# Head norms with the sums of a group of tiles on one bank, and the row, compression and key stages joined

**Profiler page.** How to read it: one execution, slowest core, us unless ns; L and a number is a source line. 1 busy time by engine, 2 the same in 40 slices (tenths; PEclk the granted TensorE clock), 3 DMA queues, 4 the chain that set the end, 5 groups by cost and what they waited for, 6 DMA issues and landing times. The chain is left out here.

```text
span 3320.9 us, 51244 instructions
## 1 busy us (share of the span) xinstructions
PE 2977.3 (90%) x19604; PEld 2841.8 (86%) x19604; DVE 1506.1 (45%) x3264; ACT 959.4 (29%) x1699; POOL 812.8 (24%) x612
## 2 busy tenths in 40 slices
PE   7979996557999889999999999938879999999998
PEld 6978886247999589999999999817869999999998
DVE  3527772725776434432432433266643441441441
ACT  4214443315554132111111222136633120120111
POOL 1125551502110132122121223252113222222221
PEclk9989998556999889999999999957979999999999
DMA  6224550031000621111111111010011111111112
GB/s 178 68 83 144 147 156 29 1 108 64 1 1 1 254 61 38 44 51 45 44 47 48 50 41 49 21 40 1 1 54 40 51 44 51 45 42 53 39 47 75
DMA packets 270119, 195.93 MB, mean 59 GB/s; under 512 B 56389, under 2 KB 260287, under 8 KB 263408
## 3 DMA queue, kind: packets, MB, share of 16 engines
q1 hardware_dynamic: 262859, 143.19, 15.1%
q0 software_dynamic: 6912, 50.33, 4.3%
q10 hardware_dynamic: 184, 0.20, 0.0%
HBM read 176.64 MB, written 24.42 MB: 61 GB/s over the span
## 5 line engine op out<-in xcount | busy, mean ns | idle before, releaser
L578 PE MATMUL ps<-xf_hi,w_hi 128*128 128x344 f32 x2352 | 756.6, 322 | 9.9 <-POOL w_lo L569 9.9
L580 PE MATMUL ps<-xf_hi,w_lo 128*128 128x344 f32 x2352 | 753.1, 320 | 0.0
L579 PE MATMUL ps<-xf_lo,w_hi 128*128 128x344 f32 x2352 | 752.5, 320 | 0.0
L569 POOL TENSOR_TENSOR w_lo<-w_raw,w_hi 128x1024 fp32r<-128x1024 f32 (+1 forms) x162 | 385.1, 2377 | 1476.6 <-ACT w_hi L565 1476.6
L578 PEld LDWEIGHTS ps<-xf_hi,w_hi 128*128 128x128 f32 x2352 | 443.5, 189 | 11.3 <-issue 11.2
L579 PEld LDWEIGHTS ps<-xf_lo,w_hi 128*128 128x128 f32 x2352 | 443.4, 189 | 0.7 <-issue 0.7
L580 PEld LDWEIGHTS ps<-xf_hi,w_lo 128*128 128x128 f32 x2352 | 443.4, 189 | 0.0
L578 PE MATMUL ps<-hid_hi,w_hi 128*128 128x344 f32 x1056 | 339.4, 321 | 0.0
L580 PE MATMUL ps<-hid_hi,w_lo 128*128 128x344 f32 x1056 | 337.6, 320 | 0.0
L579 PE MATMUL ps<-hid_lo,w_hi 128*128 128x344 f32 x1056 | 336.9, 319 | 0.0
L565 ACT CAST w_hi<-w_raw 128x1024 fp32r<-128x1024 f32 (+1 forms) x162 | 165.6, 1022 | 386.6 <-PE ps L580 384.0
(11 more groups left out here) (542 smaller groups left out, 5544.1 us busy)
## 6 DMA issues: line engine op xcount, KB each, us to landing
w_raw<-in_ffn_w_up_dram SPq DMA_DIRECT2D x44, 512.0 KB, 3.8
w_raw<-in_ffn_w_gate_dram SPq DMA_DIRECT2D x44, 512.0 KB
w_raw<-in_ffn_w_down_dram SPq DMA_DIRECT2D x32, 448.0 KB, 3.6
w_raw<-in_ffn_w_down_dram SPq DMA_DIRECT2D x16, 512.0 KB, 3.8
w_raw<-in_a_w_in_dram SPq DMA_DIRECT2D x14, 512.0 KB, 4.2
w_raw<-in_c_w_in_dram SPq DMA_DIRECT2D x10, 512.0 KB, 4.0
residual<-hT SPq DMA_DIRECT2D x1, 4128.0 KB, 13.2
hT<-residual SPq DMA_DIRECT2D x1, 4128.0 KB, 15.9
```

Of the source, the lines that this page charges most:

```text
L569: pool.tensor_tensor(self.parts.lo[:, slot, 0:kt, :], self.raw[:, slot, 0:kt, :], self.parts.hi[:, slot, 0:kt, :].bitcast(F32), ALU.subtra ...
L578: pe.matmul(psum, w_hi, x_hi, start=(a == 0), stop=False)
L579: pe.matmul(psum, w_hi, x_lo, start=False, stop=False)
L580: ins = pe.matmul(psum, w_lo, x_hi, start=False, stop=(a == kt - 1))
```

**Starting point.**

| what | value |
|---|---|
| median of three runs | 3322.59 us (3320.13 to 3324.73) |
| the profiled execution | 3323.05 us, span 3320.9 us |
| TensorE busy, VectorE, ScalarE, GpSimd | 90%, 45%, 29%, 24% of the span |
| dense product of 344 columns in F32R, mean of one | 320 ns |
| 2100 to 2143 us, dense products | TensorE busy 43.0 of 43 us, granted clock 1.00 |
| 584 to 647 us, head norm of the first layer | granted clock 0.58 |
| 683 to 696 us, rows transposed, first layer | TensorE busy 8.35 of 13 us, clock 0.76 |
| 685.2 to 694.5 us, compression weights issued | landing 6.6 us after issue at most |
| 696 to 710 us, row stores issued, first layer | TensorE busy 0.30 of 14 us |
| 710 to 736 us, compression products (64 columns) | TensorE busy 24.89 of 26 us, clock 0.50 |
| 746 to 758 us, split of three keys | VectorE busy 9.37, ScalarE 7.32 of 12 us |
| 2143 to 2207 us, head norm of the second layer | granted clock 0.58 |
| 2207 to 2222 us, rows and their stores, second layer | TensorE busy 4.07 of 15 us |
| 2222 to 2235 us, split of the keys, second layer | TensorE busy 0.00 of 13 us |

**Task.**

```python
def rms_norm(x, g):
    xf = x.astype(jnp.float32)
    y = xf * lax.rsqrt(jnp.mean(xf * xf, axis=-1, keepdims=True) + EPS)
    return (y * g.astype(jnp.float32)).astype(x.dtype)

def compress(rows, pos, w1, w2):
...
    for j in range(r):
        hid = hid + jnp.einsum('bnsgd,sdh->bngh', chunks[:, j:j + nc], w1b[j])
    return jnp.einsum('bngh,hd->bngd', jax.nn.gelu(hid), w2)
...
    q = rms_norm(q.reshape(b, t, A_KV, A_REP, HEAD_DIM), q_gain)
...
    return (q, rms_norm(heads(kc), k_gain), heads(vc), rms_norm(heads(ks), k_gain), heads(vs),
            rms_norm(heads(kw), k_gain), heads(vw), gates, u)
...
    q = rms_norm(q.reshape(b, t, C_KV, C_REP, HEAD_DIM), q_gain)
    k = rms_norm(k.reshape(b, t, C_KV, HEAD_DIM), k_gain)
```

**Change tried.** The head norm of many tiles becomes `stage_head_norms`, which works by groups of 7 or 9 tiles (one chunk of 344 positions of all tiles; in the first layer also one group of four 512-wide tiles). The sums of all tiles of a group go to different partitions of one PSUM bank: 14 or 18 rows, two for each tile. One root and one reciprocal serve the group. The result is split into a high and a low F32R part, and two products with a 0/1 matrix spread each tile's two rows over 128 partitions; VectorE then multiplies tile, gain and spread factor in one instruction. GpSimd only makes the two 0/1 matrices. The norm of the compressed prompt keys stays as it was.

`stage_rows_keys` puts the transposes into rows, the split of the wide keys and, in the first layer, the compression into one block. In the compression the two halves of the partitions alternate from product to product. The stores of rows are issued in the attention block, after its bias loads; in the first layer the window cache loads follow when the stores have landed. `stage_split_keys` is left with the compressed key of the first layer alone.

```diff
+def stage_head_norms(k, groups, gain_col):
+    nc = k.nc
+    most = max(len(tiles) for tiles in groups)
+    rows = 2 * most
+    jobs = [(g, n) for g, tiles in enumerate(groups) for n in range(len(tiles))]
+    first = [jobs.index((g, 0)) for g in range(len(groups))]
+    last = [first[g] + len(groups[g]) for g in range(len(groups))]
+    width = [tiles[0][0].shape[-1] for tiles in groups]
+    with ExitStack() as st:
+        sel = k.sb(st, "head_select", [P, most, rows])
+        rep0 = k.sb(st, "head_repeat", [rows, most, 2, HD])
+        rep = k.sb(st, "head_repeat_r", [rows, most, 2, HD], F32R)
...
+        with nc.Block() as block:
+            @block.gpsimd
+            def _(pool):
+                pool.memset(sel[:, :, :], 0.0).then_inc(s_zero, 1)
+                pool.memset(rep0[:, :, :, :], 0.0).then_inc(s_zero, 1)
+                pool.wait_ge(s_zero, 2)
+                for half in range(2):
+                    part = sel[half * HD:(half + 1) * HD, :, :]
+                    pool.affine_select(out=part, in_=part, compare_op=ALU.not_equal, fill=1.0, base=-half,
+                                       pattern=[[-2, most], [1, rows]], channel_multiplier=0).then_inc(s_sel, 1)
+                pool.affine_select(out=rep0[:, :, :, :], in_=rep0[:, :, :, :], compare_op=ALU.not_equal, fill=1.0, base=0,
+                                   pattern=[[-2, most], [-1, 2], [0, HD]], channel_multiplier=1).then_inc(s_rep0, 1)
+            @block.scalar
+            def _(act):
+                def roots(g):
+                    act.wait_ge(s_sum, last[g])
+                    if g >= 2:
+                        act.wait_ge(s_lo, g - 1)
+                    nr, w = 2 * len(groups[g]), width[g]
+                    act.activation(root[0:nr, g % 2, 0:w], k.ps[0:nr, g % 2, 0:w], ACT.Sqrt, bias=k.eps[0:nr, :],
+                                   scale=1.0 / HD).then_inc(s_root, 1)
+                def high(g):
+                    act.wait_ge(s_rec, g + 1)
+                    if g >= 2:
+                        act.wait_ge(s_out, last[g - 2])
+                    nr, w = 2 * len(groups[g]), width[g]
+                    act.copy(hi[0:nr, g % 2, 0:w], root[0:nr, g % 2, 0:w]).then_inc(s_hi, 1)
+                for j, (g, n) in enumerate(jobs):
+                    if j >= 4:
+                        act.wait_ge(s_sum, j - 3)
+                    act.activation(sq[:, j % 4, 0:width[g]], groups[g][n][0], ACT.Square).then_inc(s_sq, 1)
+                    if g and n == min(3, len(groups[g]) - 1):
+                        roots(g - 1)
+                    if g and n == len(groups[g]) - 1:
+                        high(g - 1)
+                    if g == 0 and n == 0:
+                        act.wait_ge(s_rep0, 1)
+                        act.copy(rep[:, :, :, :], rep0[:, :, :, :]).then_inc(s_rep, 1)
+                roots(len(groups) - 1)
+                high(len(groups) - 1)
+            @block.tensor
+            def _(pe):
+                pe.wait_ge(s_sel, 2)
+                def sums(g):
+                    nr, w = 2 * len(groups[g]), width[g]
+                    if g >= 2:
+                        pe.wait_ge(s_root, g - 1)
+                    for n in range(len(groups[g])):
+                        j = first[g] + n
+                        pe.wait_ge(s_sq, j + 1)
+                        pe.matmul(k.ps[0:nr, g % 2, 0:w], sel[:, n, 0:nr], sq[:, j % 4, 0:w], start=(n == 0),
+                                  stop=(n == len(groups[g]) - 1)).then_inc(s_sum, 1)
+                def spread(g):
+                    nr, w = 2 * len(groups[g]), width[g]
+                    pe.wait_ge(s_rep, 1)
+                    pe.wait_ge(s_lo, g + 1)
+                    for n in range(len(groups[g])):
+                        j = first[g] + n
+                        if j >= 6:
+                            pe.wait_ge(s_done, j - 5)
+                        out = k.ps[:, 2 + j % 6, 0:w]
+                        which = rep[0:nr, n, :, :].rearrange("p a b -> p (a b)")
+                        pe.matmul(out, which, hi[0:nr, g % 2, 0:w], start=True, stop=False)
+                        pe.matmul(out, which, lo[0:nr, g % 2, 0:w], start=False, stop=True).then_inc(s_out, 1)
+                for g in range(len(groups)):
+                    sums(g)
+                    if g:
+                        spread(g - 1)
+                spread(len(groups) - 1)
+            @block.vector
+            def _(dve):
+                dve.tensor_scalar(gain[:, :], k.cols[:, gain_col:gain_col + 1], -HD ** -0.5, None, ALU.mult).then_inc(s_gain, 1)
+                dve.wait_ge(s_gain, 1)
+                for g, tiles in enumerate(groups):
+                    nr, w = 2 * len(tiles), width[g]
+                    r = root[0:nr, g % 2, 0:w]
+                    dve.wait_ge(s_root, g + 1)
+                    dve.reciprocal(r, r).then_inc(s_rec, 1)
+                    dve.wait_ge(s_hi, g + 1)
+                    dve.tensor_tensor(lo[0:nr, g % 2, 0:w], r, hi[0:nr, g % 2, 0:w].bitcast(F32), ALU.subtract).then_inc(s_lo, 1)
+                    for n, (t, col) in enumerate(tiles):
+                        j = first[g] + n
+                        factor = gain[:, 0:1] if col is None else k.cols[:, col:col + 1]
+                        dve.wait_ge(s_out, j + 1)
+                        dve.scalar_tensor_tensor(out=t, in0=t, scalar=factor, in1=k.ps[:, 2 + j % 6, 0:w], op0=ALU.mult,
+                                                 op1=ALU.mult).then_inc(s_done, 1)
...
+def stage_rows_keys(k, kv, tok, stok, pairs, compress=None):
     nc = k.nc
     n_kv = len(kv)
     jobs = [(n, h) for n in range(n_kv) for h in range(2)] + [(n, 2) for n in range(n_kv)]
+    s_tr, s_hi = k.sem("rows_transposed"), k.sem("keys_high")
+    s_out = [k.sem("rows_out"), k.sem("rows_out_act")]
+    n_out = [(len(jobs) + 1) // 2, len(jobs) // 2]
+    with nc.Block() as block:
...
+        @block.sync
+        def _(sp):
+            if compress:
+                compress.sync(sp)
+        @block.tensor
+        def _(pe):
...
+            if compress:
+                for par in range(2):
+                    pe.wait_ge(s_out[par], n_out[par])
+                compress.tensor(pe)
+        @block.scalar
+        def _(act):
+            take(act, 1)
+            for dst, src in pairs:
+                for g in range(G):
+                    for half in range(2):
+                        act.copy(dst.hi[half * HD:(half + 1) * HD, g, :], src[g * HD:(g + 1) * HD, :]).then_inc(s_hi, 1)
+            if compress:
+                compress.scalar(act)
+        @block.vector
+        def _(dve):
+            take(dve, 0)
+            n = 0
+            for dst, src in pairs:
+                for g in range(G):
+                    rows = slice(g * HD, (g + 1) * HD)
+                    n += 2
+                    dve.wait_ge(s_hi, n)
+                    for half in range(2):
+                        dve.tensor_tensor(dst.lo[half * HD:(half + 1) * HD, g, :], src[rows, :],
+                                          dst.hi[rows, g, :].bitcast(F32), ALU.subtract)
+            if compress:
+                compress.vector(dve)
...
+class StoreRows:
+    def __init__(self, k, stores, behind=None):
+        self.s_store, self.stores, self.behind = k.sem("rows_stored"), stores, behind
+    def __call__(self, sp):
+        for dst, src in self.stores:
+            sp.dma_start(dst, src).then_inc(self.s_store, 16)
+        sp.wait_ge(self.s_store, 16 * len(self.stores))
+        if self.behind:
+            self.behind(sp)
...
+    def sync(self, sp):
         for dst, src in self.loads:
             sp.dma_start(dst, src).then_inc(self.s_w, 16)
...
+    def tensor(self, pe):
+        k, w2, hid = self.k, self.w2, self.hid
+        pe.wait_ge(self.s_w, 16 * len(self.loads))
+        for kv in range(2):
+            for s in range(16):
+                for g in range(2):
                     gr = slice(g * HD, (g + 1) * HD)
+                    ins = pe.matmul(k.ps[:, 2 * kv + g, 0:64], self.w1p[gr, kv, s, :], self.kvT[gr, kv, s:T:16],
+                                    start=(s == 0), stop=(s == 15))
+            ins.then_inc(self.s_u, 1)
...
-        stage_head_norm(k, [(qT[:, n, :], C_GAIN + 2, True) for n in range(KD)] + [(kvT[:, 0, :], C_GAIN + 3, False)])
+        stage_head_norms(k, [[(qT[:, n, chunk(c)], None) for n in range(KD)] + [(kvT[:, 0, chunk(c)], C_GAIN + 3)]
+                             for c in range(NCH)], C_GAIN + 2)
         swa = o["swa_sample"][0].rearrange("b t k g d -> b t (k g d)")
-        stage_rows(k, [kvT[:, n, :] for n in range(2)], tok, stok, [
+        stage_rows_keys(k, [kvT[:, n, :] for n in range(2)], tok, stok, [(keys, kvT[:, 0, 0:T])])
+        rows = StoreRows(k, [
             (kv_rows(o["swa_prompt"]), tok[:, TT - 1, :, :]),
             (swa[:, 127, :], stok[:, :, :]),
             (swa[:, 0:127, :], i["cache_swa"][0, :, 1:128].rearrange("b t k g d -> b t (k g d)"))])
```

(142 more changed lines are left out.)

**Effect.** The kernel now needs 2.4% less time.

The kernel takes 3241.56 us (median of four runs, 3240.21 to 3243.51) where the kernel before takes 3321.36 us: a ratio of 0.9761 (95% interval 0.9748 to 0.9774), 79.8 us faster. The profiled execution has a span of 3239.7 us, 81.2 us less than before.

| stretch (us) | before | after | saved | forecast |
|---|---|---|---|---|
| start to the first square of the first head norm | 582.8 | 583.0 | -0.2 | 0 |
| to the first copy of rows, first layer (head norm and the sample branch) | 103.6 | 85.3 | 18.3 | 16 |
| to the first bias step of attention (rows, compression, key split) | 76.3 | 43.7 | 32.6 | 22 |
| attention of the first layer, to its last product | 310.8 | 315.6 | -4.8 | 0 |
| to the first square of the second head norm | 1071.5 | 1069.6 | 1.9 | 0 |

The account below looks back on a forecast made before the run. VectorE's per-tile reciprocals were taken to bound both norms, with TensorE the limit after grouping, and store waits to idle the rows stages. Savings of 22 + 16 + 22 + 14 = 74 us gave 3249 us, range 3228 to 3288.

Parts of the forecast that it names:

- The sum: Whole kernel: 22 + 16 + 22 + 14 = 74 us saved, from both norms and both layers' rows stages.
- The first layer's rows stage: Rows, compression, key split: 9 us from compression waiting only for weights, 10 from the hidden split, perhaps 3 from alternating halves.
- The norm was limited by its reciprocals: Both head norms: VectorE sets the pace, 27 reciprocals of 2247 ns filling 58.5 us of a 64 us stage.
- TensorE's part of the new norm: Grouped norms: TensorE becomes the limit; per tile, sums 0.64 us at full clock and two spread products of 0.32 us.
- the rival: Norms: clock stays at 1.2 GHz, norms take 77 and 76 us; with stores crowding attention, 3354 us; slower 0.03.
- the alternation of the two halves of the partitions: First layer's compression: alternating row halves may give another 3 us.
- The second layer's rows stage: Second layer before attention: the stores' wait and the split, 28 us together, shrink to about 14.
- Nothing counted back in attention: Attention: stores move behind the bias loads, its DMA queues otherwise nearly empty, so no time is counted back.

**Why the prediction held, and which of its terms were off.**

**The main cause.** The change is worth 80 us because the preparations of attention, which run as blocks between barriers and so count in full, got shorter: the two head norms by 18.3 and 22.2 us, the first layer's rows, compression and key split by 32.6 us, the second layer's rows and key split by 9.8 us. With the norms alone changed, the stages of the norms shrank by 16.0 and 22.3 us and the rows stages stayed at 75.2 and 33.3 us (76.3 and 34.2 before); the kernel took 3288.6 us for 3321.1. Of the 32.6 us, 9.8 come from the compression no longer waiting behind the row stores, 11.2 from faster products in it and 11.6 from the key split that now runs beside it. The 11.2 us were tested by a run of their own (below); the other two are read from the traces, and no run puts the stores or the split back alone.

**The sum came closer than its terms.** 74 us were forecast, and the profiled executions differ by 81.2. The first layer's rows stage gave 10.6 us more than forecast, the second layer's 4.2 less, and attention lost 4.8 that were not in the sum. That these nearly cancel is luck.

**The norm was limited by its reciprocals: right, and shown.** It was forecast that one reciprocal on VectorE for every tile, 2.25 us for one of 344 columns, set the pace of the two norms of 25 and 27 tiles. With the reciprocals left out of the old norm, the norms fell from 63 and 64 us to 47 and 48 us, where GpSimd's 0.76 + 0.91 us a tile take over. Up to the first copy of rows that saves 29.5 of the 40.5 us that the change saves there, about 73%. The rest is put down to the other half of the change, which does in one VectorE instruction what GpSimd did in two; it fits that GpSimd's work filled the norm without reciprocals, but no run takes out GpSimd's part alone. A reciprocal over 18 rows takes 2.29 us, one over 128 rows 2.25 us, so packing the sums of nine tiles into the rows of one bank makes eight of nine free.

**TensorE's part of the new norm: total right, terms off.** In the new norm TensorE sums each tile's squares into two rows of one bank and later spreads these rows over 128 partitions again, with two products a tile. A tile was costed at 0.64 us for the sums and 0.64 us for the spread. The sums were right: 9 tiles took 5.4 us at the full clock, 0.60 each. The spread was sized double: 9 tiles took 3.0 us, 0.33 each. The step that failed was to take the mean duration of one dense product, 320 ns, as its cost. In the trace the products overlap, and their cost in a row is the spacing. The kernel before shows it in its dense products (window: stretch, PE, PEld, DVE, ACT and POOL busy with counts, granted clock, DMA share, GB/s):

```profile
2100.00:2143.00 43.00, 43.00 (x275) 43.00 (x274) 5.68 (x11) 2.11 (x2) 6.61 (x3) 1.00 0.05 16
```

That is 275 products in 43.0 us, 0.156 us each. The Trainium skill, "TensorE: Matmul & The Clock Gate", section "Wait — 56ns, not 53.3ns?", gives N columns over 2.4 GHz plus about 2.5 ns for the spacing at the full clock; for 344 columns that makes an estimate of 146 ns. The trace's 0.156 us is 7% above it.

What the cheaper spread saved against the forecast was spent elsewhere: the first sums, which followed 2.3 us after the start (forecast 2.5), ran at a clock of 1.2 GHz and with a gap of 1.6 us, and the last spread ran at 1.2 GHz behind the wait of 5.4 us (forecast 5) and took 6.1 us for 3.0. The stage came to 40.9 us, forecast 42. That these errors nearly cancel is luck too.

**The clock in the norms: the rival did not come.** TensorE became the busiest engine of the norm, as forecast: 29.7 of the second norm's 40 us, where VectorE was busy for 22.4. The other way that was named was a clock of 1.2 GHz throughout, with norms of 77 and 76 us. In the second norm TensorE worked without a gap from 5 us after the stage's start to the wait before the last spread, and the granted clock was at 1.00 from 8 us after the start, still within the first group of sums, to that wait. Over the two stages it was 0.73 and 0.78, where it was 0.58 before.

**The first layer's rows stage: right in kind, 22 forecast and 32.6 measured.** Two terms held: the compression starts when its weights land, 9.8 us earlier (9 forecast), and the split of the wide keys hides beside it, 11.6 us (10 forecast). The term that failed is the alternation of the two halves of the partitions from product to product, put at 3 us, for which no row gave a price, and worth 11: 128 products took 14.0 us for 25.2. With key and value alternating on one half instead, which changes the PSUM bank from product to product just as the change does, the products took 26.6 us and the kernel 3252.8 us, 11.2 more. So it is the halves that do it. Loads of weights and products alternate on TensorE, each load 0.33 us long in the trace at this clock. On one half a pair of load and product comes every 0.21 us, on alternating halves every 0.11 us, so loads and products overlap more there. The Trainium skill, "TensorE: Matmul & The Clock Gate", section "The mechanism", says that a weight load overlaps products in flight only when the row groups differ, that is, when the two use different rows of the array. That alternating halves are faster agrees with it; no run here separates the overlap of the loads from that of the products.

**The second layer's rows stage: 14 forecast, 9.8 measured.** The forecast took the stretch from 2207 to 2235 us of the kernel before, 28 us, as the stores' wait and the key split. The step that failed is that reading: the stretch from 2227.5 us on was the attention's own start. It issued its 16 bias loads then, and its first bias step came 14.8 us later. The change leaves that as it is (13.9 us). What could be saved lay in the 19.4 us from the first copy of rows to 2227.5 us, of which 10.5 are left. To find in a trace where a block ends, look for the first instruction of the next block, its DMA issues included, and not for the stretches in which engines are busy.

**Nothing counted back in attention: 4.8 us came back in the profiled execution, but the stores do not explain it.** The first layer's attention took 315.6 us for 310.8. Its length goes with how long the clock stays at 1.2 GHz at its start: 30 us in the kernel with the norms alone changed (305.2 us), 41 us in the changed kernel with the row stores held back until half of the query tiles were done (308.9), 45 us in the kernel before and in the changed kernel with key and value alternating on one half (310.8 both), 59 us in the changed kernel (315.6). The kernel with key and value alternating issues the same stores at the same place, 246 GB/s in the first 43 us, and its attention took no longer than before; and held-back stores left the kernel's time at 3242.6 us for 3241.6. That traffic alone is therefore not the cause. What decides when the clock rises there stays open: the first 43 us hold the same 197 products in the kernel before and the changed one, in 40.7 and 40.8 busy us. Each of these lengths is from one profiled execution.

**What to carry to other kernels.**

Where an instruction costs by columns and not by rows, as the reciprocal does here, first pack the rows of many tiles into one instruction, even if another engine then has to spread the result. Cost TensorE's products by their spacing in a busy stretch, not by the mean duration of one, and let products over 64 partitions alternate between the two halves of the partitions. Stores whose data no later block needs belong into a long stage: ahead of a barrier they held the first layer's compression back by 9.8 us here, in attention they cost nothing that these runs could see.

**What the runs showed of the hardware that was not expected.**

A busy TensorE is not the same as a granted full clock. In the changed kernel's attention TensorE shows as busy for 14.0 of 14 us at a clock of 0.50, and in the compression for 13.92 of 14 us at 0.50, while the dense products held 1.00. Inside the first norm of the changed kernel the clock fell from 1.00 to 0.50 and rose again 3 us later, while TensorE shows no gap: from 610.3 to 613.6 us it is busy for 3.30 of 3.30 us at 0.50, and its last gap, of 0.8 us, had ended at 607.2 us.

The start of one and the same attention stage ran at 1.2 GHz for 30 to 59 us in the profiled executions of these kernels, which moved its length by 10 us; a comparison below that size needs the stage's clock beside it.

Alternating the halves of the partitions nearly doubled the rate of products with 64 rows and 64 columns: one in 0.11 us, where the same products on one half at a time came one in 0.21 us, both at 1.2 GHz.
